# Three-pass products for the mixer's output, the gate and the gated linear attention's inputs; modulation sums moved

## The edit

The mixer's output projection, the gate `w_pg` and the four parts of `gla_w_in` are computed in three passes. The low-rank gate's small product too is in three passes, and moves between the first and second unit of q. v is computed 512 columns at a time in halves of the contraction. Of the first twelve modulation units GpSimd makes four (five before), VectorE eight. The second and third twelve, which GpSimd made during gate, q, k, v and r, are made by VectorE: five units during the gate, seven around v, and the next layer's twelve in the first feed-forward's loop, whose sums over partitions (`ada(2, 4)`) come between its two halves.

```diff
-POOL_ADA = 5
+POOL_ADA = 4
@@ TensorE, mixer's output projection
-            ordered = (5, 6, 7, 3, 4, 0, 1, 2)
             for u in range(4):
-                if u == 1:
-                    need("keysT_ready", 4)
-                unit(DC, mixed, dve, ready=mix_ready, order=ordered)
+                if u:
+                    need("keysT_ready", u)
+                    key_columns(u, 4)
+                    need("sg_done", 3)
+                wh, wl = split_unit(DC, whi_in)
+                banks = [ps[:, 2 * ((st["u"] - 1) % 2) + j, :] for j in range(2)]
...
+                        e.matmul(banks[j], wh[:, k, cols], mixed_high(k), start=(i == 0), stop=False)
...
+                        e.matmul(banks[j], wl[:, k, cols], mixed_high(k), start=False, stop=False)
...
+                        mm = e.matmul(banks[j], wh[:, k, cols], n_lo[:, k, :], start=False, stop=(i == DC - 1))
@@ TensorE, gate and GLA inputs
-            linear(4, DC, nrhs, dve, norm_chunks(3))
+            split_linear("pg", 4, whi_pg, n_hi, n_lo, dve, operand())
...
+            g_unit(parts)
+            need("glr_parts", 2)
+            for w, x in ((wglr_h, n_hi), (wglr_l, n_hi), (wglr_h, n_lo)):
+                for k in range(DC):
+                    mm = e.matmul(ps[0:16, 6, :], w[:, k, :], x[:, k, :], ...)
+            inc(mm, "glr_ready")
+            g_unit()
             need("glr_in", 32)
-            for k in range(DC):
-                need("gn_chunk", k + 1)
-                mm = e.matmul(ps[0:16, 6, :], wglr[:, k, :], nT[:, k, :], start=(k == 0), stop=(k == DC - 1))
-            inc(mm, "glr_ready")
             need("glog_in", 1)
             need("norm_full", 4)
             for h in range(GLA_H):
                 mm = e.matmul(ps[:, 4 + h, :], wgate[0:16, h * P:(h + 1) * P], glrT[0:16, :], start=True, stop=True)
                 inc(mm, "glog_a")
-            linear(4, DC, nrhs, act)
+            g_unit()
+            g_unit()
...
-            ada(1, 7)
-            with loop(e, 2, [(done, 4), (act, 4), (landed[0], 16), (landed[1], 16)]):
-                for p in range(2):
-                    unit_tok(slot(DC), nT, act, 2 * p)
...
+            need("q_sub", 1)
             need("glog_v", GLA_H)
+            need("gate_used", 11)
+            need("ada_done", 2)
...
-                    w = slot(DC)
+                    w = split_unit(DC, whi_r)
...
-            ada(2, 0)
+            ada(1, 0)
@@ TensorE, feed-forward, after the hidden loop
+                if layer == 0:
+                    ada(2, 4)
@@ GpSimd
             split_run("w_in", [(9, DC)], whi_in)
             e.wait_ge(S["cT_ready"], 1)
+            split_run("w_out", [(2, DC)], whi_in, lands=(16, 16))
             e.wait_ge(S["sg_done"], 3)
             ada(0, POOL_ADA)
...
(inside ada, after each product)
+                        if u < 2:
+                            split_run("w_out", [(1, DC)], whi_in, lands=(16,), skip=2 + u)
...
-            e.wait_ge(S["h_ready"], 2)
-            ada(1)
+            split_run("pg", [(4, DC)], whi_pg, lands=(16,) * 4)
+            split_run("gla_qk", [(2, DC)], whi_g, lands=(16,) * 2)
...
-            ada(2)
+            split_run("gla_qk", [(2, DC)], whi_g, lands=(16,) * 2, skip=2)
+            split_run("gla_v", [(4, DC)], whi_g, lands=(16,) * 4)
+            split_run("gla_r", [(4, DC)], whi_r, lands=(16,) * 4)
@@ VectorE
+            def weigh_gate(u, slot_, bank):
+                e.wait_ge(mod_landed[u % 2], 64 + 16 * (u // 2 + 1))
+                w = slot_.rearrange("p (k n) -> p k n", n=UNIT)
+                acc = ps[:, bank, 0:UNIT]
+                own(e.tensor_scalar(acc, w[:, 0, :], cT[:, 0:1], None, ALU.mult), "ada_step")
+                for k in range(1, DC - 1):
+                    own(e.scalar_tensor_tensor(out=acc, in0=w[:, k, :], scalar=cT[:, k:k + 1], in1=acc,
+                                               op0=ALU.mult, op1=ALU.add), "ada_step")
...
+                if k < 5:
+                    weigh_gate(k, gate_slot[:, k % 2, :], 4 + k % 2)
                 need("gate_open", k + 1)
...
-            modulation(1, bank=7)
+            for u in range(5, 12):
+                weigh_gate(u, val_slots[u % 2], 6 + u % 2)
...
+                if layer == 0:
+                    for i in range(FH):
+                        if i < 6:
+                            weigh_next(2 * i)
+                            weigh_next(2 * i + 1)
+                        hidden_pair(i)
+                    modulation(2, bank=4)
```

More of the change, by code:

```diff
@@ L223, in build @@
         ring_top = work[:, :, :].rearrange("p (t c) k -> p t (c k)", t=4)
-        iota16 = R.take(TOPK)
+        gap = R.at
+        whi_pg = rounded_pair("whi_pg", (gap, 22528), DC * UNIT)
         R = Region(22528 + 2 * HEADS * P)
@@ L247, in build @@
         coef = R.take(2, TOPK)
+        iota16 = R.take(TOPK)
         def slot_of(seq):
@@ L277, in build @@
         sq_low = R.take(T)
+        gate_slot = Region(12288).take(2, DC * UNIT)
         R = Region()
@@ L290, in build @@
         gtmp = R.take(GLA_H, T)
-        gtmp2 = R.take(GLA_H, T)
+        val_slots = [x.rearrange("p a k -> p (a k)") for x in (gtmp, R.take(GLA_H, T))]
+        gtmp2 = val_slots[1].rearrange("p (a k) -> p a k", k=T)
         whi_go = rounded_pair("whi_go", (gb_at, R.at), DC * UNIT)
@@ L300, in build, with gate_sum @@
         state = R.take(GLA_H, GLA_DV)
-        kd = work[:, :, :].rearrange("p (a c) k -> p a (c k)", a=2)
-        goT = nT
+        wglr_h = rounded("wglr_h", R.at, DC, 16)
+        R.take(DC, 16)
+        gate_tail = R.take(2 * UNIT)
+        kd = Region(ARENA - 2 * GLA_H * T).take(2, GLA_H * T)
+        assert R.at <= ARENA - 2 * GLA_H * T
+        goT = nT
+        def gate_sum(u):
+            if u < 6:
+                return wring[:, u // 3, DC * UNIT + u % 3 * UNIT:DC * UNIT + (u % 3 + 1) * UNIT]
+            if u < 10:
+                return state[:, u - 6, :]
+            return gate_tail[:, (u - 10) * UNIT:(u - 9) * UNIT]
         R = Region()
@@ L333, in build @@
         asum = R.take(3 * D)
+        next_slot = Region(ARENA - 3 * D - 2 * DC * UNIT).take(2, DC * UNIT)
+        next_sum = asum
         aslot_f = work[:, :, :].rearrange("p (s a) k -> p s (a k)", s=2)
@@ L423, in _ @@
             units(IN["w_pg"][0], 0, 4, DC)
+            unit(gla_in, 0, DC)
+            unit(gla_in, UNIT, DC)
             e.wait_ge(S["h_ready"], 3)
@@ L427, in _ @@
             e.dma_start(wgate[0:16, :], IN["gla_w_gate_2"][0]).then_inc(S["glr_in"], 16)
-            units(gla_in, 0, 4, DC)
-            units(gla_in, 1024, 4, DC)
+            unit(gla_in, 2 * UNIT, DC)
+            unit(gla_in, 3 * UNIT, DC)
+            for col in range(1024, 2048, 512):
+                for half in range(2):
+                    unit(gla_in, col, 4, k0=4 * half, width=512, chunks=4 if half else 1)
             units(gla_in, 2048, 4, DC)
@@ L759, in ada @@
                 for m in range(24):
-                    mm = e.matmul(ps[:, bank, m:m + 1], asum[:, m * P:(m + 1) * P], ones[:, 0:1], start=True, stop=True)
+                    of = gate_sum(m // 2)[:, m % 2 * P:(m % 2 + 1) * P] if part == 1 else asum[:, m * P:(m + 1) * P]
+                    mm = e.matmul(ps[:, bank, m:m + 1], of, ones[:, 0:1], start=True, stop=True)
                 inc(mm, "ada_cols")
@@ L913, in _, with g_unit @@
             settle()
+            marks["gla_qk"] = (st["u"], [l.at for l in landed])
+            parts = operand()
+            def g_unit(ready=None):
+                w = split_unit(DC, whi_g)
+                b = 2 * ((st["u"] - 1) % 2)
+                split_pair([ps[:, b + j, :] for j in range(2)], w, n_hi, n_lo, act, 3, ready)
+            g_unit(parts)
+            need("glr_parts", 2)
+            for w, x in ((wglr_h, n_hi), (wglr_l, n_hi), (wglr_h, n_lo)):
+                for k in range(DC):
+                    mm = e.matmul(ps[0:16, 6, :], w[:, k, :], x[:, k, :], start=(k == 0 and w is wglr_h and x is n_hi),
+                                  stop=(k == DC - 1 and x is n_lo))
+            inc(mm, "glr_ready")
+            g_unit()
             need("glr_in", 32)
[L915 to L918 removed]
             need("glog_in", 1)
@@ L1192, in _, with split_run @@
             FFN_UNITS = [(2 * FH, DC), (8, FH)]
-            def split_run(name, stretches, high, lands=None):
+            def split_run(name, stretches, high, lands=None, skip=0):
                 u, at = marks[name]
                 landed_ = [Count(x, n) for x, n in zip(w_landed, at)]
+                for i in range(skip):
+                    landed_[(u + i) % 2].add(16)
+                u += skip
                 def split(q, kc, n=16):
@@ L1459, in _, with mixed_round @@
             narrow_unit(10)
+            head_squares(cvA, work)
+            head_roots(5)
+            key_rows(0)
+            def mixed_round(k):
+                inc(e.activation(mixed_high(k), mixed(k), ACT.Copy), "nhi_ready")
+            for i in range(2):
```

(93 more changed lines are left out.)

172 lines of the change are left out of this document (126 added, 46 removed).

## The computation

```
h = h + concatenate([ya, yb, yc]) @ w_out          # mixer's output projection
h = h + peer(rmsnorm(h, g_ffn) ...)                # experts: gathered rows
gate = sigmoid(rmsnorm(h, g_ple) @ w_pg)
h = rmsnorm(h + (p @ w_pe) * gate, g_final)

mod = silu(c) @ ada_w[i] + ada_b[i]
sh1, sc1, g1, sh2, sc2, g2 = split(mod, 6)
t = modulate(x, norm_mix, sh1, sc1)
q, k, v, r, glr = split(t @ gla_w_in)              # widths 512, 512, 1024, 1024, 16
log_a = log_sigmoid(glr @ w_gate + b_gate) / 16
y = (rmsnorm(gla(q, k, v, log_a)) * silu(r)) @ gla_w_out
x = x + g1 * y
x = x + g2 * swiglu(modulate(x, norm_ffn, sh2, sc2))
```

## Baseline

| | |
|---|---|
| time, median of 3 runs | 3120.08 us (3117.65 to 3120.24) |
| the profiled execution, its own time | 3127.29 us |
| its span | 3125.7 us |
| TensorE busy | 2725.3 us (87%) |
| VectorE / ScalarE / GpSimd busy | 46% / 21% / 58% |
| chain that ended last, by engine | PE 65%, DMA 13%, POOL 9%, issue 6%, DVE 4%, ACT 3% |
| output projection starts on TensorE | 165.7 us |
| first modulation sums over partitions | 225.7 us, 7.7 us long |
| gate / low-rank gate / q and k start | 1654.6 / 1726.2 / 1739.6 us |
| modulation product between k and v | 1796.3 us, 8.1 us long |
| v (token rows, 256 wide) | 1804.3 us, 57.8 us long |
| modulation product after r | 1957.6 us, 9.0 us long |

### Profiler output for the unedited kernel

The page is one execution under the profiler, slowest core; times in us unless marked ns, Lnnn a source line. Parts: engine busy times, 40 slices in busy tenths (PEclk is TensorE's granted clock), DMA queues, the critical chain, the costliest instruction groups (busy, mean ns, idle before and its releaser), DMA issues.

```text
span 3125.7 us, 26815 instructions
## 1 busy us (share of the span) xinstructions
PE 2725.3 (87%) x8845; PEld 1626.7 (52%) x8845; DVE 1433.6 (46%) x3145; ACT 647.5 (21%) x1279; POOL 1810.9 (58%) x1358
## 2 busy tenths in 40 slices
PE   7998998777776777878888999899999799899997
PEld 6744443333332323333333386678878554688876
DVE  3865646666666666666543304421125515311111
ACT  3221122122221221122212211421110323211101
POOL 4354666767776777767767678255555210355553
PEclk9999999989998999989999998899999898999999
DMA  3366999999999999999994353022345220123321
GB/s 104 108 202 256 364 356 370 408 399 409 409 409 395 407 409 409 409 390 409 406 394 136 120 172 98 27 81 94 101 155 187 59 69 1 54 86 102 99 93 64
DMA packets 307768, 720.47 MB, mean 230 GB/s; under 512 B 24724, under 2 KB 166978, under 8 KB 307666
## 3 DMA queue, kind: packets, MB, share of 16 engines
q0 software_dynamic: 155344, 567.35, 46.5%
q1 hardware_dynamic: 132562, 131.92, 13.2%
q10 hardware_dynamic: 19760, 19.92, 2.0%
HBM read 717.02 MB, written 2.10 MB: 230 GB/s over the span
## 4 chain that ended last, share of the span: by engine, by line
PE 65%; DMA 13%; POOL 9%; issue 6%; DVE 4%; ACT 3%; SPq 0%; DVEq 0%; ACTq 0%; POOLq 0%
PE ps L828 13%; DMA arena<-in_expert_u_dram,arena 11%; PE ps L598 7%; PE ps L601 7%; PE ps L606 7%; POOL arena L1236 6%; PE ps L533 5%; PE ps L771 3%; PE ps L580 3%; PE ps L583 3%; PE ps L585 3%; POOL work L1236 2%; PE ps L949 2%; PE ps L544 2%; PE ps L1026 1%
## 5 line engine op out<-in xcount | busy, mean ns | idle before, releaser
L828 PE MATMUL ps<-arena 128*128 128x512 f32 x1488 | 748.7, 649 | 237.3 <-ACT arena L1519 160.3
L828 PEld LDWEIGHTS ps<-arena 128*128 128x128 f32 x1488 | 297.2, 207 | 667.5 <-issue 547.9
L2136 DVE CUSTOM_DVE_ANT_0 arena<-arena,ps 128x1024 f32<-128x1024 f32 x384 | 467.6, 1219 | 313.8 <-DMA arena<-in_expert_u_dram,arena 304.9
L1236 POOL DMA_INDIRECT arena<-in_expert_v_dram,arena x384 | 360.2, 938 | 202.2 <-PE ps L828 109.9
L1236 POOL DMA_INDIRECT arena<-in_expert_u_dram,arena x384 | 361.3, 941 | 148.4 <-issue 101.0
L1209 POOL TENSOR_TENSOR wlo<-wring,whi_f 128x2048 fp32r<-128x2048 f32 (+1 forms) x60 | 302.7, 5045 | 11.0 <-POOL whi_f L1205 11.0
L1205 POOL TENSOR_SCALAR whi_f<-wring 128x2048 fp32r<-128x2048 f32 (+1 forms) x60 | 125.3, 2089 | 313.0 <-DMA wring<-in_ffn_w_in_dram 209.1
L601 PE MATMUL ps<-n_hi,wlo 128*128 128x512 f32 x1024 | 260.8, 398 | 1.9 <-POOL wlo L1209 1.8
L828 PE MATMUL ps<-work,arena 128*128 128x512 f32 x496 | 235.0, 606 | 28.4 <-DMA work<-in_expert_v_dram,arena 28.4
L601 PEld LDWEIGHTS ps<-n_hi,wlo 128*128 128x128 f32 x1024 | 197.1, 193 | 46.5 <-POOL wlo L1209 3.6
L2368 DVE TENSOR_TENSOR arena<-ps,arena 128x512 f32 x44 | 30.5, 693 | 406.9 <-PE ps L606 406.9
(11 more groups left out here) (346 smaller groups left out, 3725.1 us busy)
## 6 DMA issues: line engine op xcount, KB each, us to landing
wring<-in_ffn_w_in_dram SPq DMA_DIRECT2D x44, 1024.0 KB, 5.1
arena<-in_ada_w_dram POOLq DMA_DIRECT2D x29, 1024.0 KB, 6.0
wring<-in_ffn_w_out_dram SPq DMA_DIRECT2D x16, 1408.0 KB, 6.3
wring<-in_gla_w_in_dram SPq DMA_DIRECT2D x12, 1024.0 KB, 5.6
work<-in_ada_w_dram ACTq DMA_DIRECT2D x12, 1024.0 KB, 5.4
wring<-in_w_in_dram SPq DMA_DIRECT2D x9, 1024.0 KB, 5.4
wring<-in_w_q_dram SPq DMA_DIRECT2D x8, 1024.0 KB, 10.3
arena<-in_ada_w_dram ACTq DMA_DIRECT2D x7, 1024.0 KB, 7.3
```

The lines of the kernel that those rows point to most:

```text
L828: mm = e.matmul(ps[:, 6 + q, :], diag[:, k, :], slot_of(s)[:, q * 512:(q + 1) * 512], start=(n % HEADS == 0 and k == 0), stop=last)
L1236: e.indirect_dma_start(slot_of(seq), None, table, bass.IndirectOffsetOnAxis(ap=idx_flat[:, n * TOPK + k:n * TOPK + k + 1], axis=0)).then_i ...
L2136: inc(e.tensor_tensor_reduce(slot_of(s), slot_of(s), ps[:, 4:6, :].rearrange("p a k -> p (a k)"), 1.0, 0.0, ALU.mult, ALU.add, dots[:, n % ...
```

## Forecast, written ahead of the run

TensorE was taken to bound every touched stage but one; 68 us gained to the end of r, less 4 + 3 + 10 + 4 lost, 8 given back and some 6 more, about 33 net: 3087 us, range 3062 to 3108.

## On the chip

Slower: a run takes 1.4% more time than it did.

| | before | after |
|---|---|---|
| time, median of 6 runs each | 3120.16 us | 3163.08 us (3161.72 to 3169.64) |
| ratio | | 1.014, 95% interval 1.0127 to 1.0153 |
| profiled execution, its span | 3125.7 us | 3164.1 us |
| TensorE busy | 2725.3 us | 2690.3 us |
| chain that ended last: PE / DMA / POOL / DVE / issue | 65 / 13 / 9 / 4 / 6% | 54 / 16 / 12 / 8 / 7% |

The change makes the kernel 43 us slower. TensorE has 35 us less to do, and the span is 38 us longer. The timeline of TensorE gives the start of each stage in both traces; the last column is how far the changed kernel is behind by then.

The account below looks back on a forecast made before the run.

Parts of the forecast that it names:

- the start: Mixer's output projection: no shorter; GpSimd puts two 7.1 us splits between its products, one 9.4 us product less; 4 us lost.
- about 230: At the start: time in us when TensorE takes the modulation sums, against 226 before.
- The gate, forecast 9 us: Gate: TensorE-bound, four fp32 weight units fill 57 to 58 us; in three passes it gains about 9 us.
- q, k, the low-rank gate and the moved modulation product: forecast 13 + 6 + 8: q and k gain about 13 us, low-rank gate products about 6, one modulation product leaving the way before v 8.
- 6 us for slow first units: Whole kernel: some 6 us set aside as lost to slower first units and clock dips.
- v: forecast 14 less 4 of waiting and 3 of stalls: v gains about 14 us; 4 lost waiting on VectorE's modulation sums near its end, 3 on stalls.
- r: forecast 18 us: r stage, 95 us with 60 of fp32: at 5.5 us for each of eight chunks it shrinks by some 18.
- The first feed-forward: forecast 10 us of stalls and 8 given back: Its loop: modulation loads share DMA, slack under a microsecond in 21.8, 10 us stalls; moved modulation product returns, 8 us.
- The strongest way to the other side: Feed-forward loads and products between splits stall some 30 units by 2.5 us more: 3130 us; chance of slower 0.04.

## Looking back

### Why the prediction was wrong

Forecast were 3087 us, by 33 us faster; measured were 3163 us, 43 us slower.

**The main cause: the start.** The mixer's output projection in three passes makes the experts begin 36.6 us later, at 269.9 instead of 233.3 us. With this projection alone put back as it was, with the transposes and loads around it, the kernel took 3125.5 us instead of 3163.1. The prediction allowed 4 us for this stage. The step that failed was that it priced the start by the length of GpSimd's queue alone: two splits of 7.1 us more between its products, one product of 9.4 us less, so the modulation sums could be taken at about 230 us instead of 226. The queue did grow by just these 4.8 us. But it began 11.3 us later than before (its first product at 183.9 instead of 172.6 us), so its last product ended at 233.5 us, and it didn't even set the end: the sums were taken at 259.8. Two things that the prediction had at nothing did that:

- *The order in ScalarE's queue.* The change puts the key transposes between the projection's units. ScalarE copies each one, and its copy of the last one waits for TensorE's third unit, at 212.3 us. Behind it in the same queue stand the loads of the third and fourth of VectorE's modulation units and the squares that VectorE's residual sums need. VectorE did one instruction between 195.5 and 222.2 us, TensorE waited 14.9 us before the fourth unit and 11.4 us after it. With the transposes and their copies moved ahead of the projection and nothing else, the kernel took 3138.7 us: 24.4 us back. The diff showed this order; I read it for what TensorE does and not for what stands behind it in the queue of the engine that answers.
- *VectorE stands still beside GpSimd.* While GpSimd subtracts for a split, VectorE's operation between SBUF tiles took 4.66 us instead of 0.49 and two more took 7.16 instead of 1.54. GpSimd's own modulation loads wait for what follows these operations on VectorE: they were issued at 174.1 instead of 166.3 us (the other 3.5 us of the later begin lie between issue and first product). With the splits held back until the short convolution that these operations belong to was over, on top of the moved transposes, the kernel took 3131.0 us, 7.7 us less, and the slow operations had moved to where the splits now were. The Trainium skill, SBUF — State Buffer, section "Who interferes with whom", says that a VectorE instruction with two SBUF inputs, or in a two-port mode, blocks against a GpSimd instruction that reads SBUF, and that the second to start waits for the first to finish. The trace agrees: with the splits held back, a subtraction that began 0.27 us after a GpSimd instruction took 5.07 us and not 0.68, while in the changed kernel the modulation sums, which add a tile from SBUF to one in PSUM, took 3.12 us for six in the middle of GpSimd's work.

With both out of the way the sums were taken at 229.6 us, and the late start was 6.4 us: 3.9 us because the sums began later, and 2.6 because they ran at a granted clock of 0.50 and not 0.69. Even then GpSimd didn't set the end: TensorE waited last, 4.2 us, for the square of VectorE's last residual addition, and VectorE made its eighth modulation unit, 4.1 us, just ahead of that addition. So that 229.6 is so near the forecast's "about 230" is luck. By the forecast's own terms GpSimd's last product would have ended at 222 us; it ended at 228.4.

The same hold appears once more: the splits of the gate's first two units now fall on the last expert rows, four of VectorE's additions there took 16.3 us, where each had taken 1.28, and the changed kernel goes from 36.6 to 41.1 us behind within the expert stage. That the 4.5 us are due to it was read from the traces and not tried; with the output projection put back, TensorE's wait at that place stayed, 7.1 us against 6.9 in the changed kernel and 1.9 before.

**The gate, forecast 9 us, gained 2.** TensorE's own work did fall, from 57.2 to 48.9 us. The step that failed was to read the stage's gain from TensorE's busy time, though the stage ends with VectorE's residual. From TensorE's last product to the first GLA product it took 14.4 us before and 20.4 after. Of these 6.1 us, 5.1 lie between TensorE's last product and VectorE's last addition (4.0 us before, 9.1 after). With VectorE's modulation sums cut short this tail was 5.7 us, so about 3.4 us of it came with the sums; the 1.7 left fit the fact that both banks of a unit are now finished together, which was not tried. The stage as a whole was only 0.9 us shorter with the sums cut, for TensorE's products took 2.5 us longer in that execution.

**q, k, the low-rank gate and the moved modulation product: forecast 13 + 6 + 8, less some of the 6 us for slow first units; they gained 17.8.** The moved product gave its 8 us and the low-rank gate 4 of its 6. The term that was mis-sized is q and k: 5.8 us and not 13, for they were reckoned at 10.9 us for every unit, and the first took 15.7 and the third 12.5. Some 6 us for such units had been set aside for the whole kernel.

**v: forecast 14 less 4 of waiting and 3 of stalls, gained 5.1.** v takes 44.5 us instead of 57.8. Then TensorE waits for VectorE, 9.0 us in the changed kernel and 4.2 to 4.7 us in five variants of it. The modulation sums end 0.4 us behind v, as forecast; the wait is two products between SBUF tiles that stand behind the sums in VectorE's queue. They took 4.3 us in a variant where VectorE began them just before GpSimd's next split, and 8.5 us in the changed kernel, where the split was first. So the mechanism was right for 4 us, and the rest is the hold beside GpSimd again. No unit of v waited longer than 0.4 us for its parts; the 3 us of stalls didn't come.

**r: forecast 18 us, gained 1.5.** From the first score product to the modulation product it took 94.7 us before and 93.2 after. The mean granted clock there fell from 0.89 to 0.78, and eight products that run in 1.98 us elsewhere took 3.2 to 3.8 us right after each block of narrow score products (16 columns). The step that failed was to take the chunk time of 5.5 us from a stage at full clock: a chunk's three passes took 7.0 to 8.2 us here, 59.6 us for all eight. Before, a chunk's 16 fp32 products took 7.0 us in four of the eight steps, at a granted clock of 1.00, and 64.3 us for all eight. Of the 4.7 us that this gives, 3.2 went to the score products, whose first block, behind TensorE's wait, took 6.8 us instead of 3.6. Why the clock falls in this order of products and stayed full in four steps before was not tried and stays open.

**The first feed-forward: forecast 10 us of stalls and 8 given back, lost 23.3.** This mechanism was right and the most of its size too. With the next layer's modulation loads cut to an eighth the loop was 17.3 us shorter; the modulation product that moved here took 8.9 us. The term that was mis-sized is the stalls, 10 us forecast. A weight load that shares the DMA engines lets GpSimd begin 8.7 us after the slot is free instead of 5.4 (the slot was free at 2147.6 and 2158.5 us, the splits began at 2156.3 and 2163.9), more than the slack of under a microsecond that the forecast had named.

**The strongest way to the other side** was put as stalls of 2.5 us in some 30 units, 3130 us. Stalls of that size came, in five units only; the time went to the other side at the start, where the prediction had no such case.

Together: 36.6 + 4.5 + 2.1 lost by the gate's start, 2.2 + 17.8 + 5.1 + 1.5 won back up to the end of r, 0.9 lost up to the feed-forward, 23.3 lost in it, 2.4 won in the rest: 38.4 us, the difference of the spans.

### What to carry to other kernels

When work is put between the units of another stage, follow each engine that answers to it to the next thing in its queue: here one copy of 0.6 us, held back by a unit of TensorE, held back loads and squares behind it and cost 24 us. An estimate of how long a queue gets says nothing yet of when it begins. A stage that is bound by TensorE gains its whole saving only as long as every engine behind it keeps up and the clock stays; look up whether the new shorter time still covers the load, the split and the evacuation. And before GpSimd gets new work on SBUF tiles, list what VectorE does between SBUF tiles at that time.

### What the runs showed of the hardware

- VectorE's operations between SBUF tiles stopped for as long as a GpSimd instruction on SBUF ran: 0.49 us became 4.66 us, 0.68 us became 5.07 us, and a product of 256 elements ahead of the scores took 4.60 us while a GpSimd subtraction ran from 1874.2 to 1880.5 us; sums with one input in PSUM kept their 3.12 us for six. It works the other way too: GpSimd's rounding of 2048 elements took 3.98 us instead of 1.90 where VectorE's product had begun 0.06 us before it.
- Three passes in fp32r and one product in fp32 (16 instructions for eight chunks) at full clock: 5.5 us against 7.0 us for a 128-wide output. In the score stage, at a granted clock of 0.78 in the mean, the three passes took 7.0 to 8.2 us, no less than the fp32 products at full clock.
- With modulation loads of 1 MB on a second queue beside the weight loads, 124 GB/s in the mean of the loop, a weight unit's load took 8.3 us where the median is 5.1, and the split began some 3 us later. Over fortieths of the loop the rate went between 0 and 284 GB/s; with the second stream cut to an eighth (96 GB/s in the mean) the waits fell from 2.6 to 0.8 us and less.
